# Attention's next norm and queries inside the current group, sixteen rounding pieces moved to the second router, and two reorderings in the expert loop

### What is the reference?

```python
def moba_mixer(h, w_q, w_o, kb, vb, kmean):
    B, S, D = h.shape
    q = (h @ w_q).reshape(B, S, B_HEADS, B_HEAD_DIM).transpose(0, 2, 1, 3)
    o = moba_attention(q, kb, vb, kmean)   # own block of 256 keys, causal, and the best 3 earlier blocks by q . kmean
    return o.transpose(0, 2, 1, 3).reshape(B, S, D) @ w_o

def swiglu(x, wg, wu, wd):
    return (jax.nn.silu(x @ wg) * (x @ wu)) @ wd

# per layer
h = modulate(rmsnorm(x, norm_mix[i]), sh1, sc1)
x = x + g1 * mixer(h)                      # layer 0: gated MLP, layer 1: moba_mixer
h = modulate(rmsnorm(x, norm_ffn[i]), sh2, sc2)
x = x + g2 * moe(h)                        # 8 of 64 experts a token, width 256, and one shared expert
```

### Which lines change?

In attention the norm, turning and queries of group G + 1 are done within group G: ScalarE's part after a quarter of the exponentials, VectorE's after heads 6 and 10, the turning right after the last values, the queries ahead of the output product, and the choice of blocks beside the output product. Each half of the result gets banks of its own. Of the 64 rounding pieces 6 instead of 14 stand in the block of keys and values, 42 instead of 50 in attention, and 16 in router 1. In the expert loops VectorE copies the turned hidden rows of block b - 1 before it forms the hidden rows of block b; the results have four buffers instead of two; and GpSimd issues the gather of rows one block earlier.

```diff
@@ router 1, GpSimd
                     if li == 0:
                         cast_first(e, 34, 30)
+                    else:
+                        cast_experts(e, 48, 16)
@@ expert loop, GpSimd
+                    e.wait_ge(pe_t.h, pe_t.at((li, 0)))
+                    gather(4)
                     for b in range(NB):
-                        e.wait_ge(pe_t.h, pe_t.at((li, b)))
-                        if real(b + 4):
-                            gather(b + 4)
+                        if real(b + 5):
+                            e.wait_ge(pe_t.h, pe_t.at((li, b + 1)))
+                            gather(b + 5)
                         e.wait_ge(pe_y.h, pe_y.at((li, b, 1)))
@@ expert loop, VectorE (yout has four buffers instead of two)
                     for b in range(NB + 1):
+                        if real(b - 1):
+                            turned(b - 1)
                         if real(b):
                             hidden(b)
                         if real(b - 1):
-                            turned(b - 1)
                             result(b - 1)
@@ keys and values, GpSimd
-                        cast_experts(e, 0, 14)
+                        cast_experts(e, 0, 6)
@@ attention, GpSimd
                         for G in range(NGR):
                             if G:
                                 e.wait_ge(pe_o.h, pe_o.at(("a", G - 1, 1, 1)))
-                            cast_experts(e, (14, 18, 23, 29, 37, 46, 55, 62)[G], (4, 5, 6, 8, 9, 9, 7, 2)[G])
+                            cast_experts(e, (6, 10, 14, 19, 25, 32, 39, 45)[G], (4, 4, 5, 6, 7, 7, 6, 3)[G])
@@ attention, TensorE: after the last values of group G
+                            if G + 1 < NGR:
+                                for tt in range(2):
+                                    norm_pe(e, "a", 2 * G + 2 + tt, tt)
                             e.wait_ge(dve_ot.h, dve_ot.at((G, 15)))
                             for tt in range(2):
                                 for kc in range(KC):
                                     r = e.transpose(out=psb[6 + tt][:, kc * 128:(kc + 1) * 128], in_=o_tok[:, tt, kc * 128:(kc + 1) * 128],
                                                     identity=ident_b[:])
                                 r.then_inc(pe_tr.h, pe_tr.tick(("ao", 2 * G + tt)))
+                            if G + 1 < NGR:
+                                queries(G + 1)
+                            e.wait_ge(act_hT.h, act_hT.at(("ao", 2 * G + 1)))
...
+                            if 4 <= G + 1 < NGR:
+                                for tt in range(2):
+                                    e.wait_ge(dve_g.h, dve_g.at(("bmb", G + 1, tt)))
+                                    e.matmul(ps[4 + tt][:, 0:128], lhsT=bmb[tt], rhs=ident_b[:], start=True, stop=True).then_inc(
+                                        pe_g.h, pe_g.tick((G + 1, "mask", tt)))
@@ attention, ScalarE: in the loop of exponentials
+                                if ii == len(todo) // 4 and G + 1 < NGR:
+                                    for tt in range(2):
+                                        norm_act(e, "a", 2 * G + 2 + tt)
@@ attention, VectorE: in the loop of heads, and behind it
+                                if h in (6, 10) and G + 1 < NGR:
+                                    norm_dve(e, "a", 2 * G + 2 + h // 10, 0, 1)
+                            if 4 <= G + 1 < NGR:
+                                choose(G + 1)
```

More of the change, by code:

```diff
@@ L133, in program @@
     hg_in = [sem("hg_in%d" % i) for i in range(4)]
-    y_out = [sem("y_out%d" % i) for i in range(2)]
+    y_out = [sem("y_out%d" % i) for i in range(4)]
     y_in = [sem("y_in%d" % i) for i in range(YS)]
@@ L1051, in expert_phase @@
             hidT = [sb("hidT_%d" % i, [128, 256], BF16) for i in range(2)]
-            yout = [sb("yout_%d" % i, [128, D], F32) for i in range(2)]
+            yout = [sb("yout_%d" % i, [128, D], F32) for i in range(4)]
             real = lambda x: 0 <= x < NB
@@ L1103, in _ @@
                         e.wait_ge(dve_y.h, dve_y.at((li, "y", b, 1)))
-                        e.dma_start(out=ybuf[b * 128:(b + 1) * 128, :], in_=yout[b % 2][:]).then_inc(y_out[b % 2].h, y_out[b % 2].dma((li, b)))
-                    for b in (NB - 2, NB - 1):
-                        e.wait_ge(y_out[b % 2].h, y_out[b % 2].at((li, b)))
+                        e.dma_start(out=ybuf[b * 128:(b + 1) * 128, :], in_=yout[b % 4][:]).then_inc(y_out[b % 4].h, y_out[b % 4].dma((li, b)))
+                    for b in range(NB - 4, NB):
+                        e.wait_ge(y_out[b % 4].h, y_out[b % 4].at((li, b)))
                 @block.tensor
@@ L1216, in result @@
                     def result(b):
-                        if b >= 2:
-                            e.wait_ge(y_out[b % 2].h, y_out[b % 2].at((li, b - 2)))
+                        if b >= 4:
+                            e.wait_ge(y_out[b % 4].h, y_out[b % 4].at((li, b - 4)))
                         for dh in range(2):
                             e.wait_ge(pe_y.h, pe_y.at((li, b, dh)))
-                            e.tensor_tensor(out=yout[b % 2][:, dh * 512:(dh + 1) * 512], in0=ps[6 + dh][:, :], in1=row(5, dh * 512, (dh + 1) * 512),
+                            e.tensor_tensor(out=yout[b % 4][:, dh * 512:(dh + 1) * 512], in0=ps[6 + dh][:, :], in1=row(5, dh * 512, (dh + 1) * 512),
                                             op=ALU.mult).then_inc(dve_y.h, dve_y.tick((li, "y", b, dh)))
@@ L1456, in attn_phases @@
                 maskT = kept[:, 2688:2816].bitcast(BF16)
-                bmb = kept[:, 2816:2880].bitcast(BF16)
+                bmb = [kept[:, c:c + 64].bitcast(BF16) for c in (2816, 2896)]
+                aT = [hb[tt][:].rearrange("p (k c) -> p k c", k=KC) for tt in range(2)]
                 mx = kept[:, 2880:2896]
@@ L1496, in score @@
                             diag = jt >= 2 * G
[L1497 to L1505, removed]
+                            if ii < 2:
+                                e.wait_ge(act_q.h, act_q.at((G, 6 + bank)))
+                            elif ii < 4 and G:
+                                e.wait_ge(dve_o.h, dve_o.at(("a", G - 1, 0, bank - 2)))
                             r = e.matmul(ps[bank][:, q0:TG], lhsT=kT[:, h // 2, jt * 128:(jt + 1) * 128], rhs=qT[:, h // 2, h % 2, q0:TG],
@@ L1520, in values @@
                                     e.wait_ge(dve_ot.h, dve_ot.at((G, h - 2)))
-                                elif h == 1:
-                                    e.wait_ge(act_hT.h, act_hT.at(("a", 2 * G + 1)))
+                                elif h == 1 and G:
+                                    e.wait_ge(dve_o.h, dve_o.at(("a", G - 1, 1, 1)))
+                                elif G >= 4:
+                                    e.wait_ge(act_g.h, act_g.at((G, 1)))
                             e.wait_ge(act_p.h, act_p.at((G, ii)))
@@ L1527, in values, with queries @@
                             r.then_inc(pe_pv.h, pe_pv.tick((G, ii)))
[L1529 to L1536, removed]
+                        def queries(G):
                             e.wait_ge(act_hT.h, act_hT.at(("a", 2 * G + 1)))
+                            if G == 0:
+                                e.wait_ge(w_in[0].h, w_in[0].at("q"))
                             for fc in range(8):
-                                if G == 0 and fc == 0:
-                                    e.wait_ge(w_in[0].h, w_in[0].at("q"))
                                 if fc >= 2:
@@ L1546, in _ @@
                                 r.then_inc(pe_q.h, pe_q.tick((G, fc)))
+                            if G < 4:
+                                return
                             e.wait_ge(act_q.h, act_q.at((G, 7)))
[L1548 to L1564, removed]
+                            for tt in range(2):
+                                for h in range(16):
+                                    r = e.matmul(ps[4 + tt][:, h * 8:(h + 1) * 8], lhsT=qT[:, h // 2, h % 2, tt * 128:(tt + 1) * 128],
+                                                 rhs=kmT[:, h // 2, :], start=True, stop=True)
+                                r.then_inc(pe_g.h, pe_g.tick((G, "gate", tt)))
+                        for tt in range(2):
+                            norm_pe(e, "a", tt, tt)
+                        queries(0)
+                        for G in range(NGR):
                             todo = items(G)
@@ L1578, in _ @@
                                 r.then_inc(pe_tr.h, pe_tr.tick(("ao", 2 * G + tt)))
+                            if G + 1 < NGR:
+                                queries(G + 1)
+                            e.wait_ge(act_hT.h, act_hT.at(("ao", 2 * G + 1)))
                             for tt in range(2):
-                                e.wait_ge(act_hT.h, act_hT.at(("ao", 2 * G + tt)))
                                 for dh in range(2):
-                                    if tt:
-                                        e.wait_ge(dve_o.h, dve_o.at(("a", G, 0, dh)))
```

(89 more changed lines are left out.)

### What did one profiled run look like?

The page is one execution under the profiler, slowest core; times in us unless marked ns, Lnnn a source line. Parts: engine busy times, 40 slices in busy tenths (PEclk is TensorE's granted clock), DMA queues, the critical chain, the costliest instruction groups (busy, mean ns, idle before and its releaser), DMA issues. The chain is left out here.

```text
span 5237.9 us, 68740 instructions; the slowest of 8 cores (5046.5 to 5237.9 us)
## 1 busy us (share of the span) xinstructions
PE 2908.2 (56%) x18292; PEld 1520.9 (29%) x18292; DVE 1958.7 (37%) x3655; ACT 1440.8 (28%) x2969; POOL 1503.5 (29%) x1530
## 2 busy tenths in 40 slices
PE   3677753346666666652255477784235676677600
PEld 1222321112333333320033344563122333333300
DVE  1123322643433333334631333221274533334458
ACT  1433312002222222220032465674211222223201
POOL 1111112005544545535610001000002333344365
PEclk7888875568888888885577688887567999999955
DMA  9888869988887878239996867876514888876398
GB/s 165 104 115 113 113 89 133 127 141 237 237 228 215 229 220 240 97 112 278 303 147 95 113 99 108 119 106 97 95 41 168 267 264 267 276 256 224 117 324 317
DMA packets 459057, 915.76 MB, mean 175 GB/s; under 512 B 200329, under 2 KB 276745, under 8 KB 442325
## 3 DMA queue, kind: packets, MB, share of 16 engines
q0 software_dynamic: 382816, 650.21, 62.2%
q1 hardware_dynamic: 75894, 261.14, 13.1%
HBM read 1459.30 MB, written 402.65 MB: 355 GB/s over the span
## 5 line engine op out<-in xcount | busy, mean ns | idle before, releaser
L1143 PE MATMUL ps<-m_ring,m_hgT 128*128 x3072 | 806.8, 410 | 126.6 <-ACT m_hgT L1189 111.3
L1221 DVE TENSOR_TENSOR m_yout<-ps,g2row 128x512 f32<-128x512 f32 x768 | 500.9, 687 | 564.9 <-PE ps L1163 474.1
L1163 PE MATMUL ps<-m_ring,m_hidT 128*128 x1536 | 429.6, 404 | 443.9 <-DVE m_hidT L1214 310.7
L1189 ACT ACTIVATE m_hgT<-ps 128x1024 bf16<-128x1024 bf16 x384 | 393.2, 1024 | 394.2 <-PE ps L1130 243.1
L1143 PEld LDWEIGHTS ps<-m_ring,m_hgT 128*128 128x128 bf16 x3072 | 316.2, 103 | 587.8 <-issue 374.0
L1197 ACT ACTIVATE m_sg<-ps 128x256 f32<-128x256 f32 x384 | 147.5, 384 | 1179.6 <-PE ps L1143 867.1
L1207 DVE TENSOR_TENSOR m_hid<-m_sg,ps 128x256 bf16<-128x256 f32 x384 | 161.7, 421 | 749.3 <-ACT m_sg L1197 494.8
L1336 DVE SCALAR_TENSOR_TENSOR x_tok<-m_ybt,kept,x_tok 128x1024 f32<-128x1024 f32 x256 | 329.0, 1285 | 219.0 <-DMA m_ybt<-y_scr,kept 194.6
L1078 POOL DMA_INDIRECT hb<-h_scr,kept x192 | 193.0, 1005 | 607.8 <-DVE m_hg L1236 544.3
L1290 POOL DMA_INDIRECT m_ybt<-y_scr,kept x256 | 314.1, 1227 | 178.8 <-issue 63.0
L1066 POOL DMA_INDIRECT m_ring<-w_scr,kept x192 | 189.8, 988 | 500.3 <-PE ps L1163 486.9
(11 more groups left out here) (268 smaller groups left out, 4427.4 us busy)
## 6 DMA issues: line engine op xcount, KB each, us to landing
y_scr<-m_yout SPq DMA_DIRECT2D x384, 512.0 KB
w_scr<-moe_w POOLq DMA_DIRECT2D x64, 1536.0 KB, 56.6
w_scr<-moe_w POOLq DMA_DIRECT2D x128, 512.0 KB, 43.9
wbuf<-ada_w POOLq DMA_DIRECT2D x24, 1024.0 KB, 11.7
g_w<-a_w_in POOLq DMA_DIRECT2D x32, 512.0 KB, 11.6
g_w<-a_w_out POOLq DMA_DIRECT2D x32, 512.0 KB, 6.2
x_scr<-x_tok SPq DMA_DIRECT2D x32, 512.0 KB, 8.4
x_tok<-x_scr SPq DMA_DIRECT2D x32, 512.0 KB
```

Of the source, the lines that this page charges most:

```text
L1143: r = e.matmul(ps[2 + b % 2][:, :], lhsT=hgT[b % 2][:, kc, :], rhs=w, start=kc == 0, stop=kc == KC - 1)
L1163: r = e.matmul(ps[6 + dh][:, :], lhsT=hidT[b % 2][:, f * 128:(f + 1) * 128], rhs=w, start=f == 0, stop=f == 1)
L1189: e.activation(out=hgT[b % 2][:], in_=psb[b % 2].rearrange("p (k c) -> p k c", k=KC), func=AF.Copy).then_inc(act_t.h, act_t.tick((li, b)))
L1221: e.tensor_tensor(out=yout[b % 2][:, dh * 512:(dh + 1) * 512], in0=ps[6 + dh][:, :], in1=row(5, dh * 512, (dh + 1) * 512), op=ALU.mult).th ...
```

### How long did it take before?

| what | value |
|---|---|
| time, median of 3 runs (range) | 5274.36 us (5253.45 to 5282.29) |
| the profiled execution's own time | 5239.85 us |
| its span, slowest core (all cores) | 5237.9 us (5046.5 to 5237.9) |
| TensorE busy, VectorE, ScalarE, GpSimd | 56%, 37%, 28%, 29% |
| expert loop 0, 1185 to 2325 us | TensorE busy 748.72 us, clock 0.87, DMA share 0.71 |
| keys and values until attention, 2646 to 2903 us | TensorE busy 113.37 us in the first 153 us, 34.60 us in the last 104 us |
| attention, 2900 to 3597 us | TensorE busy 514.25 us, ScalarE 448.78 us, clock 0.84, DMA share 0.76 |
| 3597 to 3707 us | TensorE busy 0.33 us, DMA share 0.47, 73 GB/s |
| router 1, 3754 to 3870 and 3870 to 4010 us | VectorE busy 85.95 and 83.08 us, DMA share 0.22 and 0.21 |
| expert loop 1, 4010 to 4960 us | TensorE busy 676.82 us, clock 0.98, DMA share 0.74 |

### What was predicted before the run?

It took the rounding stream to bound keys and values through attention, and in the expert loops counted TensorE's waits for the turned copy: 5274 - 195 + 35 - 115 = 4999, say 5000 us, 8 in 10 between 4910 and 5110.

### Faster or slower?

Faster: a run takes 5.3% less time than it did.

The changed kernel takes 5043.45 us (median of 4 runs, 5001.52 to 5105.84) against 5278.32 us (median of 4, 5253.45 to 5288.48); the ratio is 0.9471, with a 95% interval of 0.9355 to 0.9587. In some executions of either kernel the cores of one die or of both show a lower granted clock and take some per cent longer, and the ratio leaves these out: of the changed kernel it rests on 4955.54, 5001.52 and 5022.53 us, while three of the four runs behind its median are such, so the ratio of the two medians is 0.9555.

What follows compares the result with a forecast made beforehand.

Steps and rivals of the forecast that it cites:

- The rounding stream sets the end of both blocks: Keys and values, attention: GpSimd's stream, 14.8 us a piece, not an engine, sets the end; sixteen pieces fewer save about 195 us.
- Most of the shortening of attention's own work stays unseen: Attention: own compute shrinks to near 610 us, but the stream still sets the end at about 665 us instead of 804.
- the norm's work inside the exponentials: Attention: the norm's work within the exponentials gives a little of the saved waits back; no size given.
- Router 1: Router 1: sixteen pieces want 237 us beside its own stores, with 239 us between issue and first gather; 35 us charged.
- The expert loops: Expert loops: most of TensorE's 310.7 us of waits for the turned copy goes, 0.3 us a block, 115 us saved.

Runs made afterwards that it cites:

- the last two runs: Kernel before with each gather issued one block earlier, 5189.86 us (ratio 0.9936); kernel before with four result buffers instead of two, 5249.25 us (ratio 0.9974).

### Why was the prediction right, and where it was not?

The time before was 5278 us, 5000 us was forecast and 5043 us measured as a median (ratio 0.9471, forecast 0.948). The main cause of the gain is in two parts. Fewer rounding transfers, which GpSimd issues, stand ahead of the ends of the block of keys and values and of attention: moving them alone took 172 us off the two, and 206 us with attention's groups shortened as well. And the expert loops wait less for gathered rows, and not at all for result stores: 140 us on the four cores of the die that takes longer (cores 0 to 3 in both kernels) and 178 us on the mean of all eight. Router 1, where sixteen of the transfers now stand, takes 65 us of it back. This sums to 281 us of gain on the longer cores against 275 us in the forecast.

The rounding stream sets the end of both blocks: right. The forecast read from TensorE's 73.79 and 119.20 us of idle time at the blocks' ends, with nothing left to compute, that the blocks waited for transfers of 14.8 us a piece. Moving sixteen of the 64 pieces alone, with the attention's groups untouched, took keys and values from 245 to 172 us and attention from 802 to 703 us, and the kernel to 0.9834 (0.9780 to 0.9889) of its time. With the pieces put back and all else changed, attention took 812 us, of which TensorE waited 201.51 us at the end. The forecast for both blocks was 195 us, though its own parts, 63 us and 804 to 665 us, make 202; the changed kernel shows 206.

Most of the shortening of attention's own work stays unseen: right. The forecast was 610 us of compute in attention beneath 665 us of stream; the engines need 603 us and the block takes 662 us. Before, the engines needed about 695 us, so the rearranged groups take some 92 us off, of which the block shows 41: 703 us with the pieces moved alone, 662 us with both. The forecast let the norm's work inside the exponentials give back "a little". On one core TensorE's waits for exponentials rose from 11.7 to 43.7 us and for finished heads from 1.0 to 17.0 us, 48 us in all. That they come from the norms put among the exponentials was read from their place and not tested.

Router 1: mis-sized. The forecast charged 35 us, taking the stream's 237 us to fit into the router's 239. It measured 65 us. Beside the router's own stores seven pieces take 128 us instead of 104, 18.3 us a piece, and sixteen are 293 us. The store of the normed rows also takes 9.6 us instead of 2.0, and VectorE's norm waits 54.3 us for its two buffers instead of 2.9. At the end of the block VectorE stands idle for 20.7 us instead of 4.6. Together these two waits are 67.5 us longer on that core, and the stage is 68 us longer there. The Trainium skill, page DMA: Bandwidth & Descriptors, section Issuing engines are not separate DMA queues, says that transfers begun by SyncE and GpSimd end up on the same 16 DMA engines and interleave; the trace agrees, by those 2.0 and 9.6 us. Whether issuing the pieces only after the last of these stores would be cheaper wasn't tried.

The expert loops: the size was near (115 us forecast, 140 to 178 measured), the reason mostly wrong. The step that failed is that TensorE's 310.7 us of waits for the turned copy were the price, and VectorE's order their cause. With that order changed alone the loops lost 39 us and the kernel came to 0.9923 (0.9846 to 1.0001). In loop 1 of one core that wait shrank by 92.9 us, and the next one, for ScalarE's copy of the gathered rows, grew by 128.6 us. With the order put back in the changed kernel the loops took 1981 us instead of 1987.

What the forecast passed over, the gather one block earlier and four result buffers instead of two, made 146 us together, of which 32 us are shorter busy time of TensorE in a profile with a granted clock of 0.937 instead of 0.919. Its idle time ahead of the turning of gathered rows fell from 138 to 18 us over both loops (a mean over the longer die's four cores, as all such sums here). The gather alone makes 49 us (ratio 0.9936, 0.9887 to 0.9985) and the buffers alone 4 us (0.9974, 0.9924 to 1.0024); a sum of the loops scatters by up to some 50 us. With the gather alone the idle time for rows fell just as far, to 10 us, but VectorE waited 124.7 us for result stores in a stretch in which it had waited 39.7, and TensorE's idle time ahead of the down product, which needs VectorE's copy, rose from 411 to 504 us. With four buffers alone the waits for stores are gone and the idle time for rows stays, 140 us. Each edit alone leaves or uncovers the wait that the other removes.

What the copy order is worth on top of these two stays open. In the loops' time it is nothing on the longer cores (1987 against 1981 us) and 36 us on the other four; in TensorE's idle time it is 43 us on the longer cores, against 49 us of longer busy time at the lower clock of that profile (0.925 against 0.937). Nor do all cores gain in the same way: on cores 4 to 7 of the changed kernel TensorE still stands idle for 203 us ahead of the rows (260 before), and it is the down product's idle time that fell, from 304 to 95 us.

That the total came out near 5000 us is thus owed in part to luck, to misses that cancel: the router cost 30 us more, the loops gained 25 to 63 us more.

### What carries over to other kernels?

Where all engines stand idle at the end of a block while a queue still moves data, divide the queue's bytes over the stages first; work on the engines under it is invisible until then (201.51 us of idle time behind an attention that was shortened and kept its transfers). When bytes move to a stage with room, price them by their rate beside that stage's own transfers, and look for a small double-buffered store there that will wait behind them. In a pipelined loop judge an edit by the sum of the waits of all engines on its cycle: a wait that an edit removes (92.9 us) may stand again at the next semaphore (128.6 us), and two edits that give 49 and 4 us alone can give more than that sum together (146 us here, 32 of them at a higher clock). Compare TensorE's busy time and granted clock before a difference in a stage's length is put down to waits.

### What did the runs show of the hardware?

The stream of GpSimd's transfers is even. In attention, once it runs, seven pieces of 1.5 MB took 103 to 108 us in the kernels before and after, at TensorE clocks of 0.80 and 0.87 in that stage, and 128 us beside SyncE's stores. A piece costs GpSimd 1.07 us to issue and lands 59.2 us later (median, after). Between two bursts of seven GpSimd stands still for 95 to 100 us; that the queue has no room meanwhile is an inference from this rhythm and wasn't tested. The Trainium skill, page Perfetto Trace Analysis, section DMA Instruction — SWDGE (GPSIMD), says that the profiled end of such an instruction is that of writing its descriptors and not of moving the data; the trace agrees, 1.07 us against 59.2. So a block's end has to be read from the queue and not from the last issue: attention's last issue ends at 3364 us in the changed kernel, and the block at 3460.

The two dies of a chip differ in loop 0 of every profile, by 1164 against 1060 us in the kernel before, with clocks of 0.793 and 0.798 over the whole span. Within that loop TensorE's granted clock is 0.87 against 0.91 and its busy time 755 against 713 us, so 42 of the 104 us are busy time and the rest are waits. On the chip of the last two runs it is cores 4 to 7 that take longer (1139 against 997 us in loop 0 with the earlier gather alone). No run here explains this.
